# A fourth unit of seven block products in the key and value stretches of a hybrid attention layer

**Profile.** One profiled execution on the slowest core, in us unless ns is written; L12 is line 12 of the kernel. 1 busy time (PEld: TensorE's weight loads), 2 busy tenths in 40 slices (PEclk: granted clock), 3 DMA queues, 4 the chain that ended last, 5 costly groups with the idle time before them and its releaser, 6 DMA issues.

```text
span 1745.2 us, 22583 instructions
## 1 busy us (share of the span) xinstructions
PE 1737.5 (100%) x7803; PEld 1436.9 (82%) x7803; DVE 1327.2 (76%) x1397; ACT 947.2 (54%) x1283; POOL 596.2 (34%) x834
## 2 busy tenths in 40 slices
PE   9999999999999999999999999999999999999998
PEld 7888888888888888888888888888888888888886
DVE  7657666787887868886768666866686796979797
ACT  7644444554554546476537553755365664646554
POOL 2335303368494857812432242224222330000000
PEclk9999999999999999999999999999999999999999
DMA  9866678556565656666666666666666567657575
GB/s 295 255 199 193 193 235 238 178 162 182 158 184 159 178 163 172 178 214 178 187 181 205 183 190 189 196 193 185 185 201 191 172 187 230 207 191 240 179 280 217
DMA packets 181822, 344.78 MB, mean 198 GB/s; under 512 B 14944, under 2 KB 19296, under 8 KB 181216
## 3 DMA queue, kind: packets, MB, share of 16 engines
q1 hardware_dynamic: 181008, 342.58, 65.1%
q10 hardware_dynamic: 720, 0.93, 0.1%
HBM read 339.27 MB, written 4.19 MB: 197 GB/s over the span
## 4 chain that ended last, share of the span: by engine, by line
PE 92%; DVE 4%; POOL 2%; ACT 1%; issue 1%; DMA 0%; SPq 0%; ACTq 0%; DVEq 0%
PE acc L777 19%; PE acc L783 19%; PE acc L780 19%; PE acc L909 9%; PE acc L910 9%; PE acc L911 9%; POOL tok_a L653 1%; POOL qraw_t L653 1%; PE acc L1022 1%; PE heads L911 1%; PE heads L910 1%; PE heads L909 1%; DVE w_parts L1643 1%; DVE w_parts L2297 1%; PE trans L910 0%
## 5 line engine op out<-in xcount | busy, mean ns | idle before, releaser
L1643 DVE TENSOR_TENSOR w_parts<-raw,w_parts 128x1024 fp32r<-128x1024 f32 x514 | 656.3, 1279 | 340.0 <-ACT w_parts L1215 338.4
L1215 ACT ACTIVATE w_parts<-raw 128x1024 fp32r<-128x1024 f32 x514 | 543.8, 1058 | 497.7 <-PE acc L783 384.6
L777 PE MATMUL acc<-w_parts,x_parts 128*128 128x512 f32 x1536 | 601.2, 391 | 0.3 <-DVE w_parts L1643 0.2
L783 PE MATMUL acc<-w_parts,x_parts 128*128 128x512 f32 x1536 | 598.4, 390 | 0.0
L780 PE MATMUL acc<-w_parts,x_parts 128*128 128x512 f32 x1536 | 597.8, 389 | 0.0
L783 PEld LDWEIGHTS acc<-w_parts,x_parts 128*128 128x128 f32 x1536 | 288.3, 188 | 61.1 <-DVE x_parts L1685 0.3
L777 PEld LDWEIGHTS acc<-w_parts,x_parts 128*128 128x128 f32 x1536 | 288.5, 188 | 59.3 <-issue 0.6
L780 PEld LDWEIGHTS acc<-w_parts,x_parts 128*128 128x128 f32 x1536 | 288.5, 188 | 58.5
L910 PE MATMUL acc<-w_parts,x_parts 128*128 128x512 f32 x657 | 255.8, 389 | 0.0
L909 PE MATMUL acc<-w_parts,x_parts 128*128 128x512 f32 x657 | 255.8, 389 | 0.0
L911 PE MATMUL acc<-w_parts,x_parts 128*128 128x512 f32 x657 | 255.6, 389 | 0.0
(11 more groups left out here) (365 smaller groups left out, 1970.8 us busy)
## 6 DMA issues: line engine op xcount, KB each, us to landing
raw<-in_w_in SPq DMA_DIRECT2D x478, 512.0 KB, 3.7
blocks_raw<-in_w_out SPq DMA_DIRECT2D x96, 512.0 KB, 4.8
raw<-in_w_out SPq DMA_DIRECT2D x32, 512.0 KB, 4.2
raw<-in_w SPq DMA_DIRECT2D x16, 512.0 KB, 4.5
x_tok<-in_x SPq DMA_DIRECT2D x4, 1024.0 KB, 9.2
xt_raw<-in_x_t SPq DMA_DIRECT2D x7, 512.0 KB, 6.4
wpost<-in_post_w SPq DMA_DIRECT2D x4, 512.0 KB, 5.7
out<-y SPq DMA_DIRECT2D x4, 512.0 KB, 2.7
```

What stands on the lines that cost most here:

```text
L777: nc.tensor.matmul(o, stat_hi, mov_hi, start=(k == 0), stop=False)
L783: last = nc.tensor.matmul(o, stat_lo, mov_hi, start=False, stop=(k == KB - 1))
L1215: nc.scalar.activation(w_hi[:, n % SPLIT_SLOTS, :, 0:width], raw[:, n % RAW_SLOTS, :, 0:width], ACT.Copy).then_inc(hi_ready, 1)
L1643: V.tensor_tensor(w_lo[:, s, :, 0:width], raw[:, n % RAW_SLOTS, :, 0:width], w_hi[:, s, :, 0:width].bitcast(F32), ALU.subtract).then_inc(l ...
```

**Timings so far.**

| what | before |
|---|---|
| median of three runs | 1747.49 us |
| profiled execution: its own time | 1746.96 us |
| profiled execution: span | 1745.2 us |
| TensorE busy, of the span | 1737.5 us, 100% |
| VectorE busy | 1327.2 us, 76% |
| ScalarE busy | 947.2 us, 54% |
| GpSimd busy | 596.2 us, 34% |
| TensorE's waits, all | 1.2 + 1.0 + 0.2 us, none of them between 690 and 1560 us |
| VectorE busy from 764 to 792 us (units) | 24.14 of 28 us |
| first scores of mixer B, groups 0 to 3 | at 835.68, 1012.87, 1190.05 and 1367.24 us |

**Computes.**

```
h = rms_norm(x)
qa, za, ga, kc, vc, ksl, vsl, kw, vw, qb, kb, vb, zb = split(h @ w_in)
oa = nsa_mixer(qa, kc, vc, ksl, vsl, kw, vw, sigmoid(ga + b_gate))
ob = dilated_mixer(qb, kb, vb)            # softmax(rope(q) rope(k)^T + log(times seen)) v
mix = concat([oa * silu(za), ob * silu(zb)])
x = x + rms_norm(mix @ w_out)
```

**Patch.** Each joint stretch gets a fourth unit, at positions 20 to 23. Values start at position 4 instead of 7, and keys end at 24 instead of 20. Mixer B's attention moves four positions back (LATE_SHIFT from 5 to 9): scores start at position 10 of the gate chunk instead of 6. The products of probabilities and values move from positions 5 and 6 of the next chunk to 8 and 9. `later_probs` of the first part moves from step 12 of the gate chunk to step 0 of the next, and that of the later part from step 2 to step 6; `later_rest` moves to steps 1 (from 13 of the gate chunk) and 7 (from 3). The sums of x for the joint blocks become four instead of three. The core of the diff (the moved steps of keys and the sizes of buffers are left out):

```diff
-N_JOINT = 3
+N_JOINT = 4
-VALUE_START = FIRST_UNIT - 1
+VALUE_START = 4
...
-LATE_SHIFT = 5
+JOINT_KEYS = {m: N_JOINT + n for n, m in enumerate(list(range(VALUE_START)) + [m + j for m in JOINT_UNITS for j in (2, 3)])}
+JOINT_VALUES = {m: N_JOINT + n for n, m in enumerate(list(range(VALUE_START, FIRST_UNIT)) + list(range(KEYS_END, 2 * PAIRS)))}
+assert len(JOINT_KEYS) == len(JOINT_VALUES) == PAIRS - N_JOINT
+LATE_SHIFT = 9
 JOINT_STEPS = {8: 0, 13: 1}
-JOINT_HI_STEPS = {10: (0, 1), 15: (2,)}
-JOINT_LO_STEPS = {12: (0, 1), 15: (2,)}
+VALUE_STEPS_B = {LATE_SHIFT - 1: 0, LATE_SHIFT: 1}
+PROBS_STEPS = {LATE_SHIFT - 9: 0, LATE_SHIFT - 3: 1}
+JOINT_HI_STEPS = {10: (0, 1), 15: (2, 3)}
+JOINT_LO_STEPS = {12: (0, 1), 15: (2, 3)}
...
-                    if g > 0 and n in (LATE_SHIFT, LATE_SHIFT + 1):
-                        pair_values(n - LATE_SHIFT, g - 1)
+                    if g > 0 and n in VALUE_STEPS_B:
+                        pair_values(VALUE_STEPS_B[n], g - 1)
...
-                    if later is not None and at == LATE_SHIFT - 3:
-                        later_probs(later, 1)
+                    if later is not None and at in PROBS_STEPS:
+                        later_probs(later, PROBS_STEPS[at])
...
-                    if at == 7 + LATE_SHIFT:
-                        later_probs(g, 0)
...
-                    if later is not None and at == LATE_SHIFT - 2:
-                        later_rest(later, 1)
+                    if later is not None and at - 1 in PROBS_STEPS:
+                        later_rest(later, PROBS_STEPS[at - 1])
...
-                    if at == 8 + LATE_SHIFT:
-                        later_rest(g, 0)
...
-                if p - LEAD == LATE_SHIFT - 2:
-                    later_rest(GROUPS - 1, 1)
+                if p - LEAD - 1 in PROBS_STEPS:
+                    later_rest(GROUPS - 1, PROBS_STEPS[p - LEAD - 1])
```

More of the change, by code:

```diff
@@ L119 @@
 JOINT_UNITS = {FIRST_UNIT + 4 * i: i for i in range(N_JOINT)}
-JOINT_PLAIN = {m: n for n, m in enumerate(list(range(VALUE_START)) + [m + j for m in JOINT_UNITS for j in (2, 3)], N_JOINT)}
-assert len(JOINT_PLAIN) == PAIRS - N_JOINT and KEYS_END == 20
-LATE_SHIFT = 5
+JOINT_KEYS = {m: N_JOINT + n for n, m in enumerate(list(range(VALUE_START)) + [m + j for m in JOINT_UNITS for j in (2, 3)])}
+JOINT_VALUES = {m: N_JOINT + n for n, m in enumerate(list(range(VALUE_START, FIRST_UNIT)) + list(range(KEYS_END, 2 * PAIRS)))}
+assert len(JOINT_KEYS) == len(JOINT_VALUES) == PAIRS - N_JOINT
+LATE_SHIFT = 9
 JOINT_STEPS = {8: 0, 13: 1}
-JOINT_HI_STEPS = {10: (0, 1), 15: (2,)}
-JOINT_LO_STEPS = {12: (0, 1), 15: (2,)}
+VALUE_STEPS_B = {LATE_SHIFT - 1: 0, LATE_SHIFT: 1}
+PROBS_STEPS = {LATE_SHIFT - 9: 0, LATE_SHIFT - 3: 1}
+JOINT_HI_STEPS = {10: (0, 1), 15: (2, 3)}
+JOINT_LO_STEPS = {12: (0, 1), 15: (2, 3)}
 KEYS_OUT = KEYS_END - PAIRS
@@ L134, in joint_place @@
         return JOINT_UNITS[m - 1], 1
-    if m in JOINT_PLAIN:
-        return JOINT_PLAIN[m], 0
-    return (N_JOINT if m == VALUE_START else m - PAIRS), 1
+    return (JOINT_KEYS[m], 0) if m in JOINT_KEYS else (JOINT_VALUES[m], 1)
 def seven(q, i):
@@ L288, in build @@
         joint_sums, _ = sb("joint_sums", [P, 2, 4, P], offset=qr_off)
-        places = [q_lo_off, after_b, after_b + 32 * P]
+        places = [q_lo_off, after_b, after_b + 32 * P, spare + 24 * NC]
         joint_hi = [sb(f"joint_hi{i}", [P, 4, P], F32R, offset=a)[0] for i, a in enumerate(places)]
@@ L1091, in _ @@
                 for j in range(2):
-                    if 2 * n + j in (LATE_SHIFT, LATE_SHIFT + 1):
-                        pair_values(2 * n + j - LATE_SHIFT, GROUPS - 1)
+                    if 2 * n + j in VALUE_STEPS_B:
+                        pair_values(VALUE_STEPS_B[2 * n + j], GROUPS - 1)
                     if n == 0:
@@ L1461, in attention_b_frames @@
                         scale_extra(e_4, r0)
-                    if 27 <= at <= 31:
-                        move_turned(at - 27, g, 1)
+                    if at >= KEYS_END + 7:
+                        move_turned(at - KEYS_END - 7, g, 1)
                     if m - 1 in JOINT_UNITS:
@@ L1477, in attention_b_frames @@
                         nc.scalar.activation(b_v_hi[:, :], v_tok[:, 0, 0, :], ACT.Copy).then_inc(b_v_hi_ready, 1)
-                    if at < 3:
-                        move_turned(at + 5, g, 1)
-                    if at == 3:
+                    if at < KEYS_END - 17:
+                        move_turned(at + 25 - KEYS_END, g, 1)
+                    if at == KEYS_END - 17:
                         act.wait_ge(b_moved, 2 * g + 2)
                         nc.scalar.activation(b_k_hi[:, :, :], k_t[:, 0, :, :], ACT.Copy).then_inc(b_k_hi_ready, 1)
-                    if at == 7 + LATE_SHIFT:
-                        later_probs(g, 0)
                     split(C_B + 3 + 4 * g, n)
@@ L1505, in _ @@
             for p in range(LEAD, 2 * PAIRS):
-                if p - LEAD == LATE_SHIFT - 3:
-                    later_probs(GROUPS - 1, 1)
+                if p - LEAD in PROBS_STEPS:
+                    later_probs(GROUPS - 1, PROBS_STEPS[p - LEAD])
                 if p in MIX_STEPS:
@@ L2179, in attention_b_frames @@
                                         ).then_inc(b_v_ready, 1)
-                    if at == 4:
+                    if at == KEYS_END - 16:
                         dve.wait_ge(b_k_hi_ready, g + 1)
```

**Predicted.** The prediction took TensorE to bound the kernel: -2.7 us for products left out, +2.4 for waits in three query chunks and +5.5 in the output projection make 5 us more, so 1752.5 us, between 1748.6 and 1756.5.

**Outcome.** Change in run time: +0.63%.

The changed kernel takes 1758.7 us (median of five runs), against 1747.41 us for the kernel before: 11.3 us more, a ratio of 1.0063 with a 95% interval of 1.0051 to 1.0076. One of the five executions, the profiled one, took 3820.87 us, with 128x512 matmuls starting 0.44 to 0.62 us apart instead of 0.23 at a recorded granted clock of 1.0, and why stays open; all rows of after come from another execution of the same kernel, of 1758.2 us, which lies among the other four (1757.59 to 1759.47).

The account below looks back on a forecast made before the run.

Parts of the forecast that it names:

- A product left out saves 0.7 us, four of them 2.7 us.: In the four joint stretches: each loses one product of three matmuls, 0.68 us each, 2.7 us saved, all on the path.
- VectorE carries the fourth unit without holding TensorE.: In the joint stretches: VectorE's extra sums and splits fit into the added unit, with no wait of TensorE.
- The query chunks cost 0.3 to 1.4 us each, 2.4 us in all.: In three mixing chunks: TensorE waits for the late rest and evacuation, 0.3 to 1.4 us each, 2.4 us in the sum.
- The output projection costs 5.5 us.: In the output projection: VectorE's late rest and evacuation make TensorE wait 5 to 7 us, once; 5.5 us in the sum.
- A wait costs its own length.: Unstated in the prediction: its sum adds the waits of query chunks and output projection, with no term for the clock.
- The sum.: Whole kernel: -2.7 for products, +2.4 for query chunks, +5.5 for the output projection, giving 5 us more.

**Why the time was forecast too low, though in the right direction.**

The forecast was 1752.5 us, between 1748.6 and 1756.5; the kernel took 1758.7 us. The main cause of the 11.3 us is the shift of mixer B's attention by four positions (a position is one weight block, twelve matmuls, 2.72 us), not the fourth unit: with the shift alone, and three units, the kernel took 1760.74 us. The shift puts the products of probabilities and values right behind the moment at which VectorE, which is then busy without a pause, gets to the rest (low part of the probabilities) that they need. With these products two positions later everywhere the kernel took 1748.38 us.

The forecast had this mechanism. The step that failed is the sizing of its costs: it put 5.5 us for the output projection, where TensorE waited 6.9 us; nothing for the clock behind a long wait, which cost 2.0 us; 2.4 us for the three query chunks, which cost 3.7; and nothing for the fourth unit outside the joint stretches, which cost 0.5. All four erred to the same side.

- **A product left out saves 0.7 us, four of them 2.7 us.** Right. With the waits moved away, three groups take 530.3 us instead of 532.4.
- **VectorE carries the fourth unit without holding TensorE.** Right for the joint stretches, where TensorE never waits. One cost lies where the forecast did not look: the sums of x for the units are made in the first query chunk, beside the end of mixer A, and for four units VectorE takes 2.25 us for them instead of 1.72. GpSimd's copies of A's probabilities beside it took 11.94 us, against 11.40 with three units, and TensorE waits 0.7 us for a rest of these probabilities. VectorE itself was idle just ahead of that rest, so it was the copies that came late. With three units that wait is not there. The matmuls around it start 1.04 us apart, against 0.50 before, so it costs 0.5 us. That the longer sum held up the copies fits these numbers; no run changed the sum alone.
- **The query chunks cost 0.3 to 1.4 us each, 2.4 us in all.** Right in mechanism, and too low in the sum: TensorE waits 1.0 us in each, three groups take 534.0 us with these waits and 530.3 without, and moving the products away in these three chunks too brought 3.5 us, 1.2 us each.
- **The output projection costs 5.5 us.** This term of the sum was too small. TensorE waits 5.2 us at position 8, as forecast, and 1.7 us at position 1, which writes the accumulator that VectorE's late evacuation has not yet emptied. Together that is 6.9 us, at the top of the 5 to 7 us that were named and 1.4 us above the term in the sum. VectorE has no pause from 1399.2 us to the rest that ends at 1427.7 us, so the two waits together are how late it is there. Without the one at position 1, the one at position 8 would have been longer by as much; that is worked out from the timeline and no run shows it. The change puts two pieces of VectorE's work into this stretch, the transpose (1.25 us) and the rest of the first part (0.88 us); the forecast counted the first alone.
- **A wait costs its own length.** This was taken for granted, and it failed. After the wait of 5.2 us the granted clock was 0.52 for 4 us, and the matmuls there lost 2.0 us. Moving the products of this one place by two positions took away the wait and the low clock, and brought 6.9 us. The Trainium skill, in "TensorE: Matmul & The Clock Gate", section "HAM oscillation — how this bites in real kernels", says that waits for DMA put TensorE back to its lower clock, so that the work behind them starts slow; the trace agrees for this wait of 5.2 us, though it is for VectorE (granted clock 0.75 in it, 0.52 behind it), while the kernel with the products moved in the output projection alone, whose longest waits were those of 1.0, 1.2 and 1.7 us, had a mean granted clock of 1.000.
- **The sum.** -2.7 for the products, 3.7 for the query chunks, 5.2 + 1.7 for the output projection, 2.0 for the clock and 0.5 for the first query chunk give 10.4 us. The view counts a wait from the modelled end of the matmul before it. From start to start TensorE loses more: 1403.23 - 1401.14 = 2.09 us instead of 0.23 for the wait of 1.71. For the two waits of the output projection that is 0.3 us in all, so 10.7 us. The remaining 0.6 us was not traced to single instructions.

What is still missing with the products two positions later (1748.38 us, where 2.7 us less than before would be 1744.7) is for the most part VectorE at the head of the output projection, where TensorE waits 1.7 us for the evacuation and 0.5 us for a split (VectorE's rest of a weight block); the 0.5 us of the first query chunk are in it too, and about 1 us was not traced. With the evacuation put ahead of the late transpose, the wait of 1.7 us for it went, but the waits for splits grew from 0.5 to 2.0 us, and the time stayed at 1748.62 us.

GpSimd adds a little to VectorE's work. A split took 1.42 us on VectorE while GpSimd copied probabilities and 1.21 us otherwise, the rest of probabilities 0.88 us beside these copies and 0.62 us in the kernel before, where the later one ran beside none. The Trainium skill, in "SBUF — State Buffer", section "Who interferes with whom", says that a VectorE instruction with two inputs in SBUF contends with a GpSimd instruction that reads SBUF; the trace agrees with these numbers. No run took GpSimd's copies away, so what they cost TensorE stays open.

**What to carry to other kernels.**

When a saving is bought by moving other work, go through the steps of the engine that feeds TensorE at the new place and add up what stands ahead of the operand, in program order; an average of 76% busy says nothing about a chunk in which that engine has no pause for 30 us. Count every piece that the move brings there: here a transpose and a rest, of which the forecast had counted one. A move of the consumer by two positions brought back 10 of 11 us, while reordering one piece of the saturated engine's work brought nothing. Price a long wait of TensorE with more than its length: read the granted clock behind it.

**What the runs showed of the hardware that was not expected.**

A single wait of TensorE of 5.2 us, after 1420 us in which the longest wait had been 1.7 us, was enough for the granted clock to fall to its lower level, and it came back only 4 us after the work had begun again: pairs of heads took 2.15 us instead of 1.06. The kernel with the shift alone had the same wait and the same fall (granted clock 0.75 in it, 0.53 in the 4 us behind it, 1.00 after). In the kernel with the products moved in the output projection alone, whose longest waits were those of 1.0, 1.2 and 1.7 us, the mean granted clock was 1.000.

Sixteen GpSimd copies took 11.94 us where VectorE's sum of x beside them took 2.25 us, and 11.40 us where it took 1.72 us: both engines' work grew by half a microsecond, and it was the copies that reached TensorE.
